# Cross-attention values as three f32r products of high and low parts in place of one f32 product

## The diff under test

The memory values are kept as a high part (vx_hi, written by ScalarE for both banks) and a low part (vx_lo, written by VectorE for both banks, each after the high part of that bank). The turned probabilities get a high part (ScalarE) and a low part (VectorE) too. Each f32 product of probabilities and values becomes three f32r products. TensorE's waits now name the low parts, the last written.

```diff
@@ -263,10 +263,12 @@
     aT_lo = [at(f"aT_lo{i}", [P, KT, P], f32r, 177 + 8 * i) for i in range(2)]
     yT_hi = at("yT_hi", [P, KT, P], f32r, 189)
     yT_lo = at("yT_lo", [P, KT, P], f32r, 193)
-    vx = at("vx", [P, MT, D], f32, 80)
+    vx_hi = at("vx_hi", [P, MT, D], f32r, 80)
+    vx_lo = at("vx_lo", [P, MT, D], f32r, 189)
     qxT = at("qxT", [P, KT, P], f32, 92)
     Sx = at("Sx", [P, X_HEADS, N_MEM], f32, 96)
-    pTx = at("pTx", [P, KT, P], f32, 88)
+    pTx_hi = at("pTx_hi", [P, KT, P], f32r, 88)
+    pTx_lo = at("pTx_lo", [P, KT, P], f32r, 100)
     a_sq = [at(f"a_sq{i}", [P, HALF], f32, 92 + 2 * i) for i in range(2)]
     sqT_hi = [at(f"sqT_hi{i}", [P, 4, P], f32r, 96 + 4 * i) for i in range(2)]
     sqT_lo = [at(f"sqT_lo{i}", [P, 4, P], f32r, 98 + 4 * i) for i in range(2)]
@@ -432,7 +434,7 @@
         qxT_tr, qxT_out = sem("qxT_tr"), sem("qxT_out")
         xv_act, xv_dve = sem("xv_act"), sem("xv_dve")
         sx_done, sx_neg, sx_exp, sx_inv = sem("sx_done"), sem("sx_neg"), sem("sx_exp"), sem("sx_inv")
-        pTx_tr, pTx_out = sem("pTx_tr"), sem("pTx_out")
+        pTx_tr, pTx_out, pTx_low = sem("pTx_tr"), sem("pTx_out"), sem("pTx_low")
         a_done, a_tr, a_hi, a_lo = sem("a_done"), sem("a_tr"), sem("a_hi"), sem("a_lo")
         down_done, part_var, final_act, final_dve = sem("down_done"), sem("part_var"), sem("final_act"), sem("final_dve")
 
@@ -805,7 +807,7 @@
                     if j == 0:
                         pe.wait_ge(y_out, HEADS - 1 + m)
                     if j == 4:
-                        pe.wait_ge((xv_act, xv_dve)[m], 1)
+                        pe.wait_ge(xv_dve, m + 1)
                     for kk in range(2):
                         k, cs = 2 * (j % 4) + kk, slice(kk * HALF, (kk + 1) * HALF)
                         nc.tensor.matmul(psO[:, m, :], mT_hi[:, k, tile(m)], w_h[:, cs], start=(k == 0), stop=False)
@@ -901,15 +903,16 @@
 
             def x_values(half):
                 g = G_XP + half
-                pe.wait_ge(pTx_out, half + 1)
-                pe.wait_ge(xv_act, half + 1)
-                pe.wait_ge(xv_dve, half + 1)
+                pe.wait_ge(pTx_low, half + 1)
+                pe.wait_ge(xv_dve, MT * (half + 1))
                 pe.wait_ge(*g_free(g))
                 for j in range(2):
                     h = 2 * half + j
                     for m in range(MT):
-                        mm = nc.tensor.matmul(bank(g)[:, j * N_MEM:(j + 1) * N_MEM], pTx[:, 2 * h + m, :],
-                                              vx[:, m, h * N_MEM:(h + 1) * N_MEM], start=(m == 0), stop=(m == MT - 1))
+                        for part, (prob, v) in enumerate(((pTx_hi, vx_hi), (pTx_hi, vx_lo), (pTx_lo, vx_hi))):
+                            mm = nc.tensor.matmul(bank(g)[:, j * N_MEM:(j + 1) * N_MEM], prob[:, 2 * h + m, :],
+                                                  v[:, m, h * N_MEM:(h + 1) * N_MEM], start=(m == part == 0),
+                                                  stop=(m == MT - 1 and part == 2))
                 mm.then_inc(g_done, 1)
 
             def x_out_turn(half):
@@ -972,8 +975,7 @@
                 if j == 0:
                     pe.wait_ge(a_lo, f + 1)
                 if f == 0 and j == 0:
-                    pe.wait_ge(xv_act, 2)
-                    pe.wait_ge(xv_dve, 2)
+                    pe.wait_ge(xv_dve, 2 * MT)
                 pe.wait_ge(*lo_ready(n))
                 w_h, w_l = part_hi(n)
                 for i, (a, w) in enumerate(((sqT_hi, w_h), (sqT_hi, w_l), (sqT_lo, w_h))):
@@ -1204,7 +1206,11 @@
                     act.wait_ge(*used(UNIT["xv", 4 * i + 3]))
                     if i == 0:
                         act.wait_ge(pv_done, HEADS)
-                    copy(vx[:, 0, i * HALF:(i + 1) * HALF], psO[:, 0, :], xv_act, rstd[:, N_MEMT:N_MEMT + 1])
+                        act.wait_ge(turned_lo, 1)
+                        act.wait_ge(*used(UNIT["out", 7]))
+                        act.wait_ge(n_rstd, N_MEMT + 2)
+                    for m in range(MT):
+                        copy(vx_hi[:, m, i * HALF:(i + 1) * HALF], psO[:, m, :], xv_act, rstd[:, N_MEMT + m:N_MEMT + m + 1])
                 elif kind == "xexp":
                     act.wait_ge(sx_neg, i + 1)
                     for h in (2 * i, 2 * i + 1):
@@ -1213,7 +1219,7 @@
                     e.then_inc(sx_exp, 1)
                 elif kind == "pTx":
                     act.wait_ge(pTx_tr, i + 1)
-                    copy(pTx[:, 4 * i:4 * i + 4, :], psS[0][:, i * HALF:(i + 1) * HALF].rearrange("p (k t) -> p k t", t=P), pTx_out)
+                    copy(pTx_hi[:, 4 * i:4 * i + 4, :], psS[0][:, i * HALF:(i + 1) * HALF].rearrange("p (k t) -> p k t", t=P), pTx_out)
                 elif kind == "xo":
                     act.wait_ge(g_done, G_XP + i + 1)
                     act.wait_ge(sx_inv, i + 1)
@@ -1486,7 +1492,13 @@
                                                 ALU.mult).then_inc(qscale_done, 1)
                 elif kind == "xv":
                     dve.wait_ge(*used(UNIT["xv", 4 * i + 3]))
-                    nc.vector.tensor_scalar(vx[:, 1, i * HALF:(i + 1) * HALF], psO[:, 1, :], rstd[:, N_MEMT + 1:N_MEMT + 2], None, ALU.mult).then_inc(xv_dve, 1)
+                    if i == 0:
+                        dve.wait_ge(n_sq, N_X + 1)
+                    for m in range(MT):
+                        dve.wait_ge(xv_act, MT * i + m + 1)
+                        cs = slice(i * HALF, (i + 1) * HALF)
+                        nc.vector.scalar_tensor_tensor(vx_lo[:, m, cs], psO[:, m, :], rstd[:, N_MEMT + m:N_MEMT + m + 1],
+                                                       vx_hi[:, m, cs].bitcast(f32), ALU.mult, ALU.subtract).then_inc(xv_dve, 1)
                 elif kind == "xmax":
                     heads = slice(2 * i, 2 * i + 2)
                     dve.wait_ge(sx_done, i + 1)
@@ -1497,6 +1509,10 @@
                     heads = slice(2 * i, 2 * i + 2)
                     dve.wait_ge(sx_exp, i + 1)
                     nc.vector.reciprocal(x_inv[:, heads], x_sum[:, heads]).then_inc(sx_inv, 1)
+                elif kind == "pTx":
+                    dve.wait_ge(pTx_out, i + 1)
+                    ks = slice(4 * i, 4 * i + 4)
+                    low(pTx_lo[:, ks, :], quarters(psS[0][:, i * HALF:(i + 1) * HALF]), pTx_hi[:, ks, :], pTx_low)
                 elif kind == "aT":
                     dve.wait_ge(a_hi, i + 1)
                     low(sqT_lo[i % 2][:], quarters(psS[i % 2][:, 0:HALF]), sqT_hi[i % 2][:], a_lo)
```

## What the kernel has to compute

```python
def _cross_attention(h, m, w_xq, w_xk, w_xv, w_xo):
    ...
    q = (h @ w_xq).reshape(B, S, N_XATTN_HEADS, XATTN_HEAD_DIM)
    k = (m @ w_xk).reshape(B, M, N_XATTN_HEADS, XATTN_HEAD_DIM)
    v = (m @ w_xv).reshape(B, M, N_XATTN_HEADS, XATTN_HEAD_DIM)
    s = jnp.einsum('bqhd,bkhd->bhqk', q, k).astype(jnp.float32) / math.sqrt(XATTN_HEAD_DIM)
    p = jax.nn.softmax(s, axis=-1)
    o = jnp.einsum('bhqk,bkhd->bqhd', p.astype(v.dtype), v).reshape(B, S, N_XATTN_HEADS * XATTN_HEAD_DIM)
    return o @ w_xo

def reference(...):
    m = _rmsnorm(mem, g_mem)
    for _ in range(DEPTH):
        x = x + _hybrid_mixer(_rmsnorm(x, g_mix), w_in, b_forget, w_out)
        x = x + _cross_attention(_rmsnorm(x, g_xattn), m, w_xq, w_xk, w_xv, w_xo)
        x = x + _sq_relu_mlp(_rmsnorm(x, g_mlp), w_up, w_down)
    return _rmsnorm(x, g_final)
```

## Baseline

| | |
|---|---|
| time, median of 3 runs | 412.03 us (411.84 to 413.5) |
| time of the profiled execution | 412.57 us |
| its span, slowest core (all cores 408.4 to 410.5) | 410.5 us |
| TensorE busy | 401.0 us, 98% |
| VectorE busy | 292.5 us, 71% |
| ScalarE busy | 288.0 us, 70% |
| share of the chain that ended last | PE 83%, ACT 7%, DVE 5%, issue 3%, DMA 2% |
| granted TensorE clock, mean of the cores' | 0.995 to 0.999 |
| DMA busy share, 300 to 320 us and 320 to 340 us | 0.83 and 0.98 |

### Its profile

One profiled execution on the slowest core, in us unless ns is written; L12 is line 12 of the kernel. 1 busy time (PEld: TensorE's weight loads), 2 busy tenths in 40 slices (PEclk: granted clock), 3 DMA queues, 4 the chain that ended last, 5 costly groups with the idle time before them and its releaser, 6 DMA issues.

```text
span 410.5 us, 5740 instructions; the slowest of 8 cores (408.4 to 410.5 us)
## 1 busy us (share of the span) xinstructions
PE 401.0 (98%) x2096; PEld 344.9 (84%) x2096; DVE 292.5 (71%) x445; ACT 288.0 (70%) x435; POOL 22.7 (6%) x19
## 2 busy tenths in 40 slices
PE   9999999999999999999999999999999999999994
PEld 8888888788888888999999998788887778888873
DVE  3546523366768677889998869885478899986695
ACT  4655757376668676899986754875556999985782
POOL 1000000004400220221000000000000000000000
PEclk9999999999999999999999999999999999999999
DMA  7989627842182102143139999999997999999901
GB/s 163 265 223 266 220 73 201 248 119 74 43 243 59 51 6 54 52 106 106 53 105 247 296 223 316 285 309 323 340 333 247 290 291 324 308 338 314 310 29 53
DMA packets 57939, 81.16 MB, mean 198 GB/s; under 512 B 6264, under 2 KB 31176, under 8 KB 57768
## 3 DMA queue, kind: packets, MB, share of 16 engines
q1 hardware_dynamic: 57784, 80.73, 66.4%
q0 software_dynamic: 128, 0.07, 0.1%
HBM read 80.19 MB, written 0.89 MB: 198 GB/s over the span
## 4 chain that ended last, share of the span: by engine, by line
PE 83%; ACT 7%; DVE 5%; issue 3%; DMA 2%; SPq 0%; ACTq 0%; POOL 0%; DVEq 0%; POOLq 0%
PE psG L727 18%; PE psO L981 7%; PE psG L622 4%; PE psG L623 3%; PE psG L624 3%; PE psO L761 3%; DVE w_lo L1294 3%; ACT w_hi L1029 3%; PE psS L750 3%; PE psG L967 2%; PE psG L966 2%; PE psG L965 2%; DMA raw<-in_w_in 2%; PE psG L792 2%; PE psG L794 2%
## 5 line engine op out<-in xcount | busy, mean ns | idle before, releaser
L1294 DVE TENSOR_TENSOR w_lo<-raw,w_hi 128x1024 fp32r<-128x1024 f32 (+1 forms) x119 | 139.1, 1210 | 38.1 <-ACT w_hi L1029 38.0
L1029 ACT ACTIVATE w_hi<-raw 128x1024 fp32r<-128x1024 f32 (+1 forms) x127 | 128.3, 1046 | 36.1 <-DMA raw<-in_w_in 18.6
L727 PE MATMUL psG<-hT_hi,w_hi 128*128 128x512 f32 (+1 forms) x128 | 46.7, 365 | 0.0
L727 PE MATMUL psG<-hT_hi,w_lo 128*128 128x512 f32 (+1 forms) x128 | 45.7, 357 | 0.0
L727 PE MATMUL psG<-hT_lo,w_hi 128*128 128x512 f32 (+1 forms) x128 | 45.6, 356 | 0.0
L1136 ACT ACTIVATE k_hh<-k_scaled 64x512 fp32r<-64x512 f32 (+1 forms) x32 | 18.1, 565 | 16.0 <-DVE k_scaled L1414 15.6
L1270 POOL TENSOR_TENSOR w_lo<-raw,w_hi 128x1024 fp32r<-128x1024 f32 x8 | 19.2, 2402 | 165.1 <-ACT w_hi L1029 165.1
L727 PEld LDWEIGHTS psG<-hT_hi,w_lo 128*128 128x128 f32 x128 | 24.0, 188 | 2.5
L727 PEld LDWEIGHTS psG<-hT_lo,w_hi 128*128 128x128 f32 x128 | 24.1, 188 | 2.3
L727 PEld LDWEIGHTS psG<-hT_hi,w_hi 128*128 128x128 f32 x128 | 24.1, 188 | 2.2
L965 PE MATMUL psG<-w_hi,aT_hi 128*128 128x512 f32 x64 | 25.3, 395 | 0.3 <-ACT a_sq L1231 0.3
(11 more groups left out here) (246 smaller groups left out, 908.6 us busy)
## 6 DMA issues: line engine op xcount, KB each, us to landing
raw<-in_w_up SPq DMA_DIRECT2D x32, 512.0 KB, 13.3
raw<-in_w_down SPq DMA_DIRECT2D x32, 512.0 KB, 14.6
raw<-in_w_in SPq DMA_DIRECT2D x23, 512.0 KB, 7.3
xT<-in_xT SPq DMA_DIRECT2D x16, 256.0 KB, 8.2
x_nat<-in_x SPq DMA_DIRECT2D x8, 512.0 KB, 6.8
raw<-in_w_out SPq DMA_DIRECT2D x8, 512.0 KB, 12.2
raw<-in_w_xv SPq DMA_DIRECT2D x8, 512.0 KB, 14.8
raw<-in_w_xq SPq DMA_DIRECT2D x8, 512.0 KB, 19.0
```

What stands on the lines that cost most here:

```text
L727: mm = nc.tensor.matmul(dst, w[:, tile(k)], h[:, k, tok], start=(r == 0), stop=(r == 3 * KT - 1))
L1029: nc.scalar.activation(dst, src, ACT.Copy, scale=scale).then_inc(done, 1)
L1294: nc.vector.tensor_tensor(dst, src, hi.bitcast(f32), ALU.subtract).then_inc(done, 1)
```

## Measured

Run time stayed within half a per cent, up by 0.41%.

The changed kernel takes 413.9 us (median of 6 runs, 413.51 to 414.19); the kernel before, measured again beside it, 411.95 us (6 runs, 411.84 to 413.5). The ratio of their means is 1.0041, with a 95% interval of 1.0027 to 1.0056: 1.7 us slower, between 1.1 and 2.3 (the medians differ by 1.95). The profiled execution has a span of 411.9 us on its slowest core (all cores 410.1 to 411.9); the median core went from 409.05 to 410.7 us.

A forecast was written before the change was run, and what follows sets the result against it. The prediction took TensorE to set the time around the change; -0.58 us for the cheaper product, +0.5 and +0.95 us for two waits gave +0.9 us, so 412.9 us, range 411.3 to 414.8.

The forecast's parts named there:

- That TensorE sets the time here, and nothing behind takes a delay back: Around the change, 242 to 300 us, TensorE runs without wait; residual, norm and first relu follow the output projection's end.
- The low parts of the probabilities: Before the value product: 0.7 us each, ready well before their product because a whole value unit stands between.
- That twelve f32r products cost less than eight f32 instructions: Value product, each half: 1.44 us in place of 1.73, so 0.58 us less over two halves.
- The wait in the first half: Next value unit: TensorE waits about 0.5 us, as VectorE is in w_lo until about 281.9 us.
- the discount: First half's wait: the end of the f32 scores hides some of it, leaving about 0.5 us.
- The wait in the second half: Value product's second half: low parts out at 297.7 and 298.4 us, TensorE wants them at 297.46; wait about 0.95 us.
- The way to 415 us: MLP weights: about 2.8 us of added VectorE work frees raw buffers later, weights come late; slower by over 0.5%: chance 0.17.

## Review

### Why the time rose by 1.7 us, and where the prediction's sum fell short

**The cause.** The kernel is slower because TensorE, which had no wait in this stage, now waits twice for the low parts of the memory values. Measured from start to start of its instructions this costs 0.78 us ahead of the fifth of the eight value units and 1.59 us ahead of the second half of the value product. The cheaper product gives back 0.30 us in each half. 0.78 + 1.59 - 0.60 = 1.77 us; the distance to the end of the kernel grew by 1.75, the measured time by 1.7 (a ratio of 1.0041, 1.0027 to 1.0056). With the hand-over of high and low parts kept and the product made f32 again, the way to the end of the kernel was 2.39 us longer than before; with the three passes and the old hand-over it was 0.54 us shorter. These are the two terms, each by itself. The spans of cores with the full clock say the same: 2.4 to 2.6 us longer and 0.6 to 0.7 shorter.

**That TensorE sets the time here, and nothing behind takes a delay back: right.** The prediction read this from a timeline in which it saw no wait between 242 and 300 us; there is one, of 0.20 us at 261.20, well ahead of the change. Behind the cross-attention no distance between TensorE's milestones changed by more than 0.03 us, so each wait went into the time in full. The low parts of the probabilities were in time, as forecast: the second half's were out at 291.68 us, long before the product at 300.40.

**That twelve f32r products cost less than eight f32 instructions: right, and in size.** The prediction took 0.12 us for each f32r product of 256 columns, 1.44 us in place of 1.73; measured were 1.43 us in the first half, and 0.30 us less in each half. The Trainium skill, "FP8 and Floating Point Precision", section "TensorE Precision Notes", says that a true f32 product goes through the array in four passes; three passes would then take three quarters of the f32 time, an estimate of 1.30 us where the trace has 1.43. The direction agrees, the gain is smaller than that ratio.

**The wait in the first half: right in kind, 0.5 us predicted and 0.78 measured.** The prediction said that VectorE would still be in the low part of a weight unit when the high part is out. It was: that instruction ran from 281.65 to 282.88 us and the high part came at 282.20. With one wait in place of two and the hand-over moved ahead of that unit in both engines' order, the delay fell by 0.61 us; with one wait alone it had stayed. What went wrong is the discount. Without one the prediction's own numbers give 281.9 + 0.7 - 281.83 = 0.77 us; it took off about 0.3 for the end of the f32 scores, which no row bears out. The trace gives back 0.11 us there (behind the wait the next product follows after 0.31 us, before the change after 0.42), and the terms that the sum left out undo that: TensorE starts 0.14 us behind the low part's end (283.54 to 283.68). That the undiscounted figure fits to 0.01 us is partly luck.

**The wait in the second half: right in kind, mis-sized, 0.95 us predicted and 1.59 measured.** This term is the larger part of the miss. The prediction put the first low part straight behind the first high part. In the trace the high part was out at 298.44 us and the low part started at 298.89, 0.45 to 0.46 us later on every core. VectorE's instruction carried a wait for TensorE's last product, long met, and the wait for ScalarE's high part stood ahead of it as an instruction of its own. With only the wait for ScalarE left, the low part started 0.03 us after the high part's end and TensorE's stage was 0.43 us shorter. The rival reading, that VectorE is held up by ScalarE's second copy alone, which reads the neighbour bank and writes the same buffer, falls: that copy ran beside it just as before. The Trainium skill, "Perfetto Trace Analysis", section "Identifying Dependency Chains", says that an instruction with several waits may have semaphore instructions of their own put ahead of it. The trace agrees: on VectorE's queue such an instruction from the line of this wait ends at about 298.5 us. But why the low part starts 0.40 us behind that instruction isn't shown. Elsewhere in the same trace low parts with a semaphore instruction ahead and a met wait of their own started about 0.1 us behind the high part (hT_lo at 19.07 us, 0.11 behind its high part; w_lo at 323.38, 0.10). So the experiment shows that the hole goes with the line of the met wait in this place, and not that a met wait costs 0.45 us. Whether it would do to let the late wait, not the met one, ride on the instruction wasn't tried. The other 0.2 us of the miss have two parts that the sum had at nothing: TensorE's start 0.10 us behind the last low part (300.30 to 300.40), and a slower beginning of the twelve products behind the wait, 1.50 us where they took 1.43 in the kernel with the passes alone, which had no wait there.

**The way to 415 us: it didn't come.** The prediction's worst case was VectorE's added work delaying the weights of the MLP. VectorE's busy time rose by 2.5 us (median of the cores 292.5 to 295.0), close to the 2.8 of the prediction, but behind 290 us ScalarE waited for the MLP's weights 3.4 us per core, before as after (mean of the cores), and the MLP's pace is unchanged.

**The number.** 412.9 us was forecast, 413.9 measured, inside 411.3 to 414.8. The rise, +0.9 us, came out at +1.7, about twice as much: the product's gain was right in size, and the two waits were too small by 0.28 and 0.64 us. The range held because it was wide, 3.5 us around a change of 1.7; it would have held without any change too.

### What to carry to other kernels

Where a value is split between two engines, the high part by one and the low part by the other, the copies that ran side by side become a line, and the consumer waits for the end of that line: add up the whole line, from the producer's last product, and look for what already stands in the second engine's queue. A saving in TensorE's passes (0.6 us here) is soon paid away by it (2.4 us). And where an instruction has to react at once to another engine, try it with that one wait, without those that it implies; it was 0.43 us here for deleting a line that changed nothing else. It needn't be as much elsewhere: another instruction with a second, met wait started 0.11 us behind its high part.

### What was not expected of the hardware

- In one place VectorE started 0.45 us after the high part's end while it carried a long-met wait beside the late one, and 0.03 us after it once the met wait was left out. Where VectorE had other work in that time, in the first half, leaving it out changed nothing (TensorE's distance from the last score product to the first turn of the probabilities was 3.74 and 3.75 us). In other places of the same trace the same arrangement cost about 0.1 us and not 0.45; what makes the difference is open.
- VectorE read one bank of psO and the high part while ScalarE read the next bank and wrote the same tile, and neither was slower: 1.27 us for ScalarE's pair and 1.41 us for VectorE's, with VectorE's first low part beside ScalarE's second copy or behind it.
- The granted clock could be 0.81 of full speed from about 15 to 175 us and then return to 1.00, with TensorE busy all the time (with the three passes alone 25.00 of 25.00 us both from 25 to 50, at 0.81, and from 175 to 200, at 1.00), on some cores of a die and not on the others, with the same program; that made a core's span 20 us longer and hid a difference of 2 us, while distances inside the stage repeated to 0.02 us.
